# A limit of three gathers in flight on GpSimd's queue

## The chip, the cores and the metric

The kernel runs on one core of a Trainium2 chip. The metric is the device time of one execution in microseconds; lower is better. The time stated before the change is the median of three runs.

## The reference

One layer of an encoder trunk on 512 tokens of width 1024, all in float32. It has two parts.

The mixing part is adaLN, one input projection, eight heads of two-dimensional neighbourhood attention and four heads of differential attention, an output projection, and a residual with layer norm.

The second part is the one that matters here: a retrieval of single-neuron experts by product keys. Each token makes 8 queries (heads), and each query picks its best 16 of 16384 experts. Every expert is one row of 1024 numbers in `expert_down` and one in `expert_up`:

```
s_half = einsum('chpk,pnk->chpn', qc, sub_keys)      # scores against two sets of 128 keys
top_s, top_i = top_k(s_half, 16)                     # 16 best of each half, then 16 best of the 256 sums
g = softmax(best_s)
act = gelu(einsum('chkd,cd->chk', expert_down[expert], xc))
out = einsum('chk,chkd->cd', g * act, expert_up[expert])
```

So for each of 512 tokens, 8 x 16 rows of 4 KB are read from each of the two tables: 537 MB in all. A residual and a layer norm end the layer.

## The kernel before, in words

The 512 tokens lie as 4 tiles of 128 tokens, one token to a partition. The first 310 us or so compute the mixing part. Then the retrieval begins, and its loop runs over 512 slots (`SETS`): 32 heads of tokens (`HEAD_AT`, 4 tiles x 8 heads) times 16 experts. In slot `at`, one expert of each of 128 tokens is handled.

A gather is an indirect DMA that GpSimd issues (line 696): it reads, for each of 128 partitions, the row whose number stands in `expert_idx[:, at]`, 4 KB to a partition, 512 KB in all. Each slot has a down gather and an up gather, 1024 together. `gather_order` (lines 235 to 245) writes their order out: down gathers run ahead, and the up gather of a slot comes 7 down gathers later (`UP_LAG`), 4 at the end. From there on the two kinds mostly alternate.

A gather lands in a place, a buffer of 128 x 1024 numbers (`places`, lines 357 to 361). There are 11 at first, and up to 12 more become free late, when weights that lay there are no longer needed; three of the first are lent only for a time. `place_for` (line 257) chooses for each gather the place whose last user is the oldest. Before a gather is issued, `wait_for_place` (line 665) makes GpSimd wait until that last user is through: VectorE's reduction of a down gather (semaphore `dot_done`), or TensorE's product of an up gather (`up_done`). A landed gather raises its place's semaphore `place_in_use` by 16; `USES` holds how often the place had been filled by then, so a count of 16 x `USES` says that this gather has landed.

What the other engines do for a slot:

- VectorE waits for the down gather, multiplies it by the tokens and sums (line 1545). Between slots it chooses the next head's experts (`choose`), weighs four experts at a time (`weigh`, line 1500) and does steps of layer norms.
- ScalarE applies gelu to four dots at a time (line 1008) and writes, per slot, a diagonal matrix with the 128 tokens' weights (line 1178).
- TensorE waits for that diagonal and for the up gather, and adds the weighted rows with two products of 128x128 by 128x512 (line 954). `SCHEDULE` (line 158) puts steps of queries, key scores, transposes and output projections behind them, one to four to a slot (line 768 is a query's step, line 750 a broadcast of a layer norm's row).
- SyncE loads weights and stores results.

GpSimd has nothing to do in this loop but to issue gathers. Its order around the change: wait for the indices of a new head (line 683), some waits in the first gathers, the norms of the last tile's heads just ahead of gather 11 (line 694), the wait for the place (line 695), the gather (line 696).

Of the kernel before, what the change touches and what calls it, by code (L numbers as in the profile page):

```python
# [80 lines left out]
PLACES = 11  # L81
LENT = {0: 62, 1: 44, 6: 196}
LATE_PLACES = [(0, ("query", (1, 3, 1, 1))), (1, ("query", (1, 3, 2, 2))), (2, ("query", (2, 3, 2, 2)))]
PLACE_SETS = 16
QUARTER = 4
UP_LAG = QUARTER + 3
FIRST_UP = UP_LAG
CLOSE_FROM, CLOSE_LAG = SETS - 4 * QUARTER, QUARTER

# [94 lines left out]
RESIDUAL_AFTER = {12: 0, 16: 1, 28: 2}  # L184
WEIGHED = [QUARTER * (n + 1) for n in range(HEADS * QUARTER - 1)]
STEPS = {}
# [48 lines left out]
def gather_order():  # L235

    order, ups = [], 0
    for at in range(SETS):
        order.append(("down", at))
        for _ in range(2):  # L240
            if at >= FIRST_UP and ups <= at - (UP_LAG if at < CLOSE_FROM else CLOSE_LAG):
                order.append(("up", ups))
                ups += 1
    order += [("up", at) for at in range(ups, SETS)]
    return order


GATHERS = gather_order()
PLACE_OF, LAST_USE, USES = {}, {}, {}
# [7 lines left out]
def place_for(n):  # L257
# [5 lines left out]
    for p in range(PLACES, ALL_PLACES):  # L263
        if not _held[p] and downs >= RELEASED_AT[RELEASED_BY[p]] + PLACE_SETS:
            return p
# [11 lines left out]
def at_head(a, head):  # L277

    return a[:, head * TOPK:(head + 1) * TOPK]
# [17 lines left out]
def build(nc, x, c, w_ada, b_ada, w_in, w_out, na_rpb, t5_bias, lambda_q1, lambda_k1, lambda_q2,  # L297
# [3 lines left out]
    with ctx:  # L301
# [3 lines left out]
        def sem(name):  # L305
            return ctx.enter_context(nc.semaphore(name))
# [165 lines left out]
        place_in_use = [sem(f"place_in_use{i}") for i in range(ALL_PLACES)]  # L472
# [139 lines left out]
        @block.gpsimd  # L612
        def _(pool):
            steps = [0]

            def link(ins):
                steps[0] += 1
                ins.then_inc(pool_step, 1)
                pool.wait_ge(pool_step, steps[0])

            nc.gpsimd.memset(rpb_t, 1.0).then_inc(ones_set, 1)
            link(nc.gpsimd.memset(ident[:, :], 0.0))
            nc.gpsimd.affine_select(out=ident[:, :], in_=ident[:, :], compare_op=ALU.not_equal, fill=1.0,
                                    base=0, pattern=[[-1, P]], channel_multiplier=1).then_inc(consts, 1)
            nc.gpsimd.iota(iota16[:, :], [[1, TOPK]], base=0, channel_multiplier=0,
                           allow_small_or_imprecise_dtypes=True).then_inc(consts, 1)
            link(nc.gpsimd.memset(neg_half, -0.5))
            nc.gpsimd.memset(ones_row[:, :], 1.0).then_inc(consts, 1)

            pool.wait_ge(row_summed, TILES - 2)  # L630
            nc.gpsimd.tensor_scalar(mean4[:, 2:4], x_sums[:, 0, 2:4], -1.0 / D, None, ALU.mult).then_inc(mean_ready, 1)
            pool.wait_ge(sq_summed, TILES - 2)
            link(nc.gpsimd.tensor_scalar(var4[:, 2:4], x_sums[:, 1, 2:4], 1.0 / D, LN_EPS, ALU.mult, ALU.add))
            link(nc.gpsimd.tensor_tensor(rstd4[:, 2:4], var4[:, 2:4], neg_half[:, 2:4], ALU.pow))
            nc.gpsimd.tensor_tensor(shift4[:, 2:4], mean4[:, 2:4], rstd4[:, 2:4], ALU.mult).then_inc(shift_ready, 1)
            pool.wait_ge(x_agg, 2)
            nc.gpsimd.tensor_scalar(mean4[:, 0:2], x_mean_var[:, :, 0], -1.0, None, ALU.mult)
            link(nc.gpsimd.tensor_scalar(var4[:, 0:2], x_mean_var[:, :, 1], LN_EPS, None, ALU.add))
            link(nc.gpsimd.tensor_tensor(rstd4[:, 0:2], var4[:, 0:2], neg_half[:, 0:2], ALU.pow))
            nc.gpsimd.tensor_tensor(shift4[:, 0:2], mean4[:, 0:2], rstd4[:, 0:2], ALU.mult).then_inc(shift_ready, 1)  # L640

            def head_norms(t):

                pool.wait_ge(squares_ready, t + 1)
                if t > 0:
                    pool.wait_ge(mixed_ready, t)
                link(nc.gpsimd.tensor_scalar(var4, head_squares[:, t % 2, :], 1.0 / P, LN_EPS, ALU.mult, ALU.add))  # L647
                nc.gpsimd.tensor_tensor(rstd4, var4, neg_half, ALU.pow).then_inc(rstd_ready, 1)

            def row_norm(n):  # L650

                pool.wait_ge(var_ready, n + 1)
                link(nc.gpsimd.tensor_scalar(ln_var_eps, mean_var[:, 1:2], LN_EPS, None, ALU.add))
                nc.gpsimd.tensor_tensor(ln_rstd, ln_var_eps, neg_half[:, 0:1], ALU.pow).then_inc(rstd_ready, 1)

            head_norms(0)
            row_norm(0)
            row_norm(1)
            head_norms(1)
            head_norms(2)  # L660

            def wait_for_place(gather):

                before = LAST_USE[gather]
                if before is None:
                    if PLACE_OF[gather] >= PLACES:
                        pool.wait_ge(pe_group, INDEX[RELEASED_BY[PLACE_OF[gather]]] + 1)  # L670
                    return
                kind, at = before
                if kind == "down":
                    pool.wait_ge(dot_done, at + 1)
                else:
                    pool.wait_ge(up_done, at + 1)

            last = len(ATT) - 1
            for n, gather in enumerate(GATHERS):
                kind, at = gather  # L680
                place = PLACE_OF[gather]
                if kind == "down" and at % TOPK == 0:
                    pool.wait_ge(idx_ready, at // TOPK + 1)
                if n == 2:
                    pool.wait_ge(pe_group, INDEX[("values", (ATT.index((2, NA_PAIRS - 1)),))] + 1)
                elif n == 3:
                    pool.wait_ge(dve_evac, EVAC[INDEX[("scores", (last, 1))]][1])
                elif n == 6:
                    pool.wait_ge(pe_group, INDEX[("probs_t", (last,))] + 1)
                elif n == 7:  # L690
                    pool.wait_ge(dve_evac, EVAC[INDEX[("values", (last,))]][1])
                    pool.wait_ge(pe_group, INDEX[("values", (last,))] + 1)
                elif n == PLACES:
                    head_norms(TILES - 1)
                wait_for_place(gather)
                nc.gpsimd.indirect_dma_start(  # L696
                    places[place], None, (expert_down if kind == "down" else expert_up)[0],
                    bass.IndirectOffsetOnAxis(expert_idx[:, at:at + 1], 0)).then_inc(place_in_use[place], 16)
# [3 lines left out]
        def _(pe):  # L702
# [116 lines left out]
            for g, (kind, args) in enumerate(FIRST_GROUPS):  # L819
# [31 lines left out]
                elif kind == "ada":  # L851

                    _, i, _ = args
                    pe.wait_ge(ada_summed, i - ADA_FIRST + 3)
                    last = product(ps[:, :], [(ones, ada_sum[:, i % 2, :])])
# [126 lines left out]
        def _(act):  # L982
# [13 lines left out]
            def gate(head):  # L996

                act.wait_ge(idx_ready, head + 1)
                if head >= 2:
                    act.wait_ge(weight_done, (head - 1) * QUARTER)  # L1000
                nc.scalar.activation(gate_exps[:, head % 2, :], at_head(gate_arg, head), ACT.Exp,
                                     accum_out=gate_sum[:, head % 2:head % 2 + 1]).then_inc(gate_done, 1)

            def expert_gelu(head, q):

                lo = q * QUARTER
                act.wait_ge(dot_done, head * TOPK + lo + QUARTER)
                nc.scalar.activation(acts[:, head % 2, lo:lo + QUARTER], at_head(dots, head)[:, lo:lo + QUARTER],  # L1008
# [629 lines left out]
```

## Time and profile before

| | |
|---|---|
| median of 3 runs | 1814.69 us (1808.34 to 1816.06) |
| profiled execution: time, span | 1814.79 us, 1813.0 us |
| TensorE busy | 1483.8 us (82%) |
| VectorE busy | 1117.0 us (62%) |
| GpSimd busy | 985.0 us (54%) |
| ScalarE busy | 438.1 us (24%) |
| DMA rate over the span | 334 GB/s |
| mean granted TensorE clock | 0.948 of full speed |

The span runs from the first to the last instruction; the time is a little longer. Busy time of GpSimd is the time of its gather instructions, not of the transfers that they start. The DMA share is the mean busy share of the core's 16 DMA engines.

### The profile page before, as it was taken

Reading aid. Unit: us, or ns where it says so; the run is one execution under the profiler, and the core shown is the slowest. Engines: PE = TensorE matmul, PEld = TensorE weight load, DVE = VectorE, ACT = ScalarE, POOL = GpSimd, SP = SyncE. Lnnn points to the kernel's source line nnn. Section 1 sums busy time; section 2 is a strip of 40 time slices with the busy share of each in tenths; the row PEclk is TensorE's granted clock in tenths of the full one; section 3 lists DMA queues with packets and bytes.
Section 4 is the critical chain, followed back from the end, with each engine's and each line's share of the span. In section 5 each row is a group of like instructions: output and inputs, shape, how many; then the busy total and the mean of one; then the engine's idle time right before and its main releaser. Section 6 shows DMA issues by size and latency. Waiting matters only on the chain.

```text
span 1813.0 us, 14456 instructions
## 1 busy us (share of the span) xinstructions
PE 1483.8 (82%) x4072; PEld 693.9 (38%) x4072; DVE 1117.0 (62%) x2733; ACT 438.1 (24%) x1119; POOL 985.0 (54%) x1054
## 2 busy tenths in 40 slices
PE   6999989898988998677987987866878777676775
PEld 5444457535433553222433433422434222222222
DVE  5550267886676766676566665846755856766644
ACT  3111345432221322122221212211221211112111
POOL 1000001566666666666566666666666666666663
PEclk9999998999999999997999999988899999999899
DMA  9967402999999999999899999999999999999996
GB/s 309 384 233 117 159 5 56 336 374 357 383 377 383 407 393 377 353 380 359 317 353 409 391 363 373 378 365 372 354 382 362 367 378 357 364 379 377 359 383 247
DMA packets 190905, 606.02 MB, mean 334 GB/s; under 512 B 30929, under 2 KB 31337, under 8 KB 190667
## 3 DMA queue, kind: packets, MB, share of 16 engines
q0 software_dynamic: 147456, 536.94, 77.6%
q1 hardware_dynamic: 42315, 65.35, 11.2%
q10 hardware_dynamic: 1056, 2.82, 0.5%
q8 instruction: 34, 0.56, 0.1%
q14 instruction: 44, 0.36, 0.1%
HBM read 601.69 MB, written 3.34 MB: 334 GB/s over the span
## 4 chain that ended last, share of the span: by engine, by line
PE 35%; POOL 20%; issue 15%; DVE 11%; DMA 11%; another core or an unknown queue 7%; ACT 2%; SPq 1%; POOLq 0%; DVEq 0%
PE pair L954 17%; POOL big L696 15%; PE pair L706 9%; POOL region_v L696 5%; DMA region_v<-in_expert_up,expert_idx 3%; DVE big L1545 3%; PE pair L768 3%; DMA big<-in_expert_up,expert_idx 3%; DMA big<-in_expert_down,expert_idx 2%; PE pair L794 2%; DVE region_v L1545 1%; DMA region_v<-in_expert_down,expert_idx 1%; PE pair L733 1%; PE pair L813 1%
## 5 line engine op out<-in xcount | busy, mean ns | idle before, releaser
L954 PE MATMUL pair<-big 128*128 128x512 f32 x1460 | 732.2, 629 | 183.4 <-issue 84.8
L1545 DVE CUSTOM_DVE_ANT_0 big<-big,pair 128x1024 f32<-128x1024 f32 x368 | 446.9, 1219 | 266.2 <-DMA big<-in_expert_down,expert_idx 164.6
L954 PEld LDWEIGHTS pair<-big 128*128 128x128 f32 x1460 | 268.8, 197 | 568.3 <-issue 528.1
L696 POOL DMA_INDIRECT big<-in_expert_up,expert_idx x365 | 347.5, 952 | 210.3 <-issue 97.0
L696 POOL DMA_INDIRECT big<-in_expert_down,expert_idx x368 | 349.3, 949 | 166.0 <-issue 99.1
L954 PE MATMUL pair<-region_v,big 128*128 128x512 f32 x548 | 279.8, 635 | 72.5 <-issue 41.0
L1178 ACT ACTIVATE big<-ident,big 128x128 f32<-128x128 f32 x512 | 163.6, 390 | 344.4 <-issue 147.7
L1545 DVE CUSTOM_DVE_ANT_0 region_v<-region_v,pair 128x1024 f32<-128x1024 f32 x135 | 164.2, 1220 | 83.9 <-DMA region_v<-in_expert_down,expert_idx 57.8
L954 PEld LDWEIGHTS pair<-region_v,big 128*128 128x128 f32 x548 | 102.7, 200 | 211.6 <-issue 205.1
L696 POOL DMA_INDIRECT region_v<-in_expert_down,expert_idx x135 | 128.3, 951 | 60.0 <-issue 36.3
L1008 ACT ACTIVATE big<-big 128x4 f32<-128x4 f32 x128 | 26.2, 205 | 552.9 <-issue 296.0
L696 POOL DMA_INDIRECT region_v<-in_expert_up,expert_idx x137 | 129.2, 943 | 54.5 <-issue 36.5
L768 PE MATMUL pair<-big 128*128 128x256 f32 (+1 forms) x640 | 145.0, 345 | 15.2 <-issue 12.4
L706 PE MATMUL pair<-big 128*128 128x512 f32 (+1 forms) x368 | 151.5, 568 | 0.0
L768 PEld LDWEIGHTS pair<-big 128*128 128x128 f32 x640 | 106.8, 195 | 103.5 <-issue 100.6
L647 POOL TENSOR_SCALAR small<-x_sums 128x4 f32<-128x4 f32 x4 | 0.8, 196 | 258.4 <-ACT big L1058 258.4
L706 PEld LDWEIGHTS pair<-big 128*128 128x128 f32 x368 | 69.6, 193 | 79.9 <-issue 79.6
L1047 ACT ACTIVATE big<-pair 128x512 f32<-128x512 f32 (+2 forms) x74 | 32.6, 452 | 228.2 <-remote 174.5
L1500 DVE SCALAR_TENSOR_TENSOR big<-big 128x4 f32<-128x4 f32 x128 | 28.6, 223 | 74.4 <-ACT big L1008 45.8
L794 PE MATMUL pair<-big 128*128 128x512 f32 x128 | 63.5, 596 | 2.6 <-issue 1.7
L1459 DVE CUSTOM_DVE_ANT_1 big<-pair,big 128x256 f32<-128x256 f32 x32 | 12.2, 420 | 60.3 <-PE pair L813 60.3
L1008 ACT ACT_TABLE_LOAD x38 | 48.8, 1283 | 0.7
(161 smaller groups left out, 1141.9 us busy)
## 6 DMA issues: line engine op xcount, KB each, us to landing
big<-in_w_ada SPq DMA_DIRECT2D x8, 2048.0 KB, 21.9
big<-in_w_in SPq DMA_DIRECT2D x5, 2048.0 KB, 13.1
big<-in_w_ada SPq DMA_DIRECT2D x16, 512.0 KB, 11.9
big<-in_w_query SPq DMA_DIRECT2D x4, 2048.0 KB
big<-in_expert_down,expert_idx POOLq DMA_INDIRECT x368
big<-in_expert_up,expert_idx POOLq DMA_INDIRECT x365
big<-in_w_out SPq DMA_DIRECT2D x2, 2048.0 KB
big<-na_scr SPq DMA_DIRECT2D x24, 128.0 KB, 4.9
```

What stands on the lines that cost most here:

```text
L696: nc.gpsimd.indirect_dma_start(places[place], None, (expert_down if kind == "down" else expert_up)[0], bass.IndirectOffsetOnAxis(expert_id ...
L706: last = nc.tensor.matmul(ps, a, b, start=(i == 0), stop=(i == len(pairs) - 1))
L733: last = nc.tensor.matmul(bank[b], h_t[:, k, b * P:(b + 1) * P], w_slot[ADA_FIRST][:, k, :], start=(k == 0), stop=(k == KB - 1))
L768: return nc.tensor.matmul(ps[:, 0:n * P], w_slot[query_slot(c, first)][:, k, b * P:(b + 1) * P], src, start=(k == 0), stop=(k == KB - 1))
L794: return nc.tensor.matmul(ps[:, :], src, w_slot[OUT_SLOT[s]][:, k, :], start=(k == 0), stop=(k == KB - 1))
L813: last = nc.tensor.matmul(ps[:, at * OCTET:(at + n) * OCTET], qk_t[rows, q_at, t * P:(t + 1) * P], qk_t[rows, k_at, first * OCTET:(first + ...
L954: last = nc.tensor.matmul(pair[t % 2][:, s * HALF:(s + 1) * HALF], diag[:, j, :], places[place][:, s * HALF:(s + 1) * HALF], start=(h == 0 ...
L1008: nc.scalar.activation(acts[:, head % 2, lo:lo + QUARTER], at_head(dots, head)[:, lo:lo + QUARTER], ACT.Gelu).then_inc(gelu_done, 1)
L1047: nc.scalar.activation(dst, ps, ACT.Copy).then_inc(act_evac, 1)
L1178: nc.scalar.activation(diag[:, j, :], ident[:, :], ACT.Copy, scale=weights[:, head % 2, j:j + 1]).then_inc(diag_done, 1)
L1500: v.scalar_tensor_tensor(out=weights[:, k, lo:lo + QUARTER], in0=gate_exps[:, k, lo:lo + QUARTER], scalar=gate_sum[:, k:k + 1], in1=acts[: ...
L1545: v.tensor_tensor_reduce(out=places[place], in0=places[place], in1=u_cur[:, :], scale=1.0, scalar=0.0, op0=ALU.mult, op1=ALU.add, accum_ou ...
```

## The change

From gather 11 on, GpSimd waits, behind the wait for the place, until the third gather in front in `GATHERS` has landed.

```
 PLACE_SETS = 16
+IN_FLIGHT = 3
 QUARTER = 4
...
                 wait_for_place(gather)
+                if n >= PLACES:
+                    landed = GATHERS[n - IN_FLIGHT]
+                    pool.wait_ge(place_in_use[PLACE_OF[landed]], 16 * USES[landed])
                 nc.gpsimd.indirect_dma_start(
```

## Rows read from the trace of the kernel before

**Rows 1.** The page: the gathers' DMA queue, and the engines' busy time.

```profile
PE 1483.8 (82%) x4072; PEld 693.9 (38%) x4072; DVE 1117.0 (62%) x2733; ACT 438.1 (24%) x1119; POOL 985.0 (54%) x1054
...
q0 software_dynamic: 147456, 536.94, 77.6%
```

**Rows 2.** Windows: stretch; busy us of PE, PEld, DVE, ACT, POOL; clock, DMA share, GB/s.

```profile
335.40:1791.30 1455.90, 1168.86 (x2835) 511.99 (x2835) 943.19 (x2306) 326.82 (x848) 961.22 (x1013) 0.95 0.97 371
...
1400.00:1600.00 200.00, 142.69 (x282) 51.34 (x283) 127.11 (x318) 39.62 (x111) 133.19 (x142) 0.96 0.97 371
```

**Rows 3.** Timeline, GpSimd: gather 11 and the last. Start, duration, idle before.

```profile
335.44 1.06 POOL L696 DMA_INDIRECT x_sb<-in_expert_down,expert_idx  x1 [0.20 <-issue]
...
1791.26 0.94 POOL L696 DMA_INDIRECT big<-in_expert_up,expert_idx  x1 [0.30 <-issue]
```

**Rows 4.** Timeline, GpSimd, from 1050 us: a restart after a wait.

```profile
1050.03 0.94 POOL L696 DMA_INDIRECT big<-in_expert_up,expert_idx  x1 [2.88 <-remote]
1051.27 0.93 POOL L696 DMA_INDIRECT big<-in_expert_down,expert_idx  x1 [0.30 <-issue]
```

**Rows 5.** Chain of waits, whole run: pieces from issue to landing (start, duration).

```profile
1007.66 6.55 DMA big<-in_expert_down,expert_idx
...
1051.27 5.00 DMA big<-in_expert_down,expert_idx
...
1615.23 4.26 DMA big<-in_expert_up,expert_idx
...
1654.94 5.13 DMA region_v<-in_expert_up,expert_idx
```

**Rows 6.** Timeline, GpSimd, around 1615 and 1654 us.

```profile
1615.23 0.94 POOL L696 DMA_INDIRECT big<-in_expert_up,expert_idx  x1 [4.86 <-PE pair L954]
...
1652.14 1.25 POOL L696 DMA_INDIRECT big<-in_expert_up,expert_idx  x1 [2.77 <-remote]
1653.70 0.94 POOL L696 DMA_INDIRECT big<-in_expert_down,expert_idx  x1 [0.31 <-issue]
1654.94 0.94 POOL L696 DMA_INDIRECT region_v<-in_expert_up,expert_idx  x1 [0.30 <-issue]
```

**Rows 7.** Timeline, VectorE and GpSimd, 342 to 345 us.

```profile
342.70 1.22 DVE L1545 CUSTOM_DVE_ANT_0 big<-big,pair 128x1024 f32<-128x1024 f32 x1
...
344.20 0.93 POOL L696 DMA_INDIRECT big<-in_expert_up,expert_idx  x1 [2.60 <-DVE big L1545]
```

**Rows 8.** Windows: five just after a restart, and one (1060) of unbroken issues.

```profile
1105.90:1111.10 5.20, 5.20 (x16) 2.71 (x15) 5.10 (x11) 0.93 (x3) 3.98 (x5) 1.00 0.92 295
...
1051.70:1056.90 5.20, 4.25 (x12) 1.80 (x10) 1.64 (x3) 2.98 (x5) 3.98 (x5) 1.00 0.93 303
1060.00:1065.00 5.00, 3.78 (x11) 1.71 (x10) 4.61 (x17) 1.28 (x4) 3.78 (x5) 1.00 1.00 393
729.80:735.00 5.20, 2.43 (x6) 0.88 (x5) 2.38 (x9) 1.28 (x4) 3.95 (x5) 0.87 0.92 326
...
1469.30:1473.50 4.20, 4.20 (x9) 1.54 (x7) 2.11 (x9) 1.28 (x4) 3.29 (x4) 0.80 0.89 280
...
872.50:877.70 5.20, 5.20 (x16) 2.73 (x15) 2.25 (x9) 0.89 (x3) 3.98 (x5) 1.00 0.91 320
```

**Rows 9.** Chain of waits near the end: the last five slots on TensorE.

```profile
1792.66 8.84 PE pair L954 x20
```

**Rows 10.** The page's DMA issues: weight loads of the queries (one before the loop).

```profile
big<-in_w_query SPq DMA_DIRECT2D x4, 2048.0 KB
```

**Rows 11.** Timeline, TensorE: a usual slot, and a slow one from 858 us.

```profile
858.81 3.78 PE L954 MATMUL pair<-big 128*128 128x512 f32 x4
862.52 3.78 PE L750 MATMUL pair<-mods,ones_row 1*128 1x512 f32 x4
...
1003.17 0.59 PE L768 MATMUL pair<-big 128*128 128x256 f32 x2
...
1003.94 1.96 PE L954 MATMUL pair<-region_v,big 128*128 128x512 f32 x4 [0.17 <-DMA region_v<-in_expert_up,expert_idx]
```

More of the change, by code:

```diff
@@ L84 @@
 PLACE_SETS = 16
+IN_FLIGHT = 3
 QUARTER = 4
@@ L695, in _ @@
                 wait_for_place(gather)
+                if n >= PLACES:
+                    landed = GATHERS[n - IN_FLIGHT]
+                    pool.wait_ge(place_in_use[PLACE_OF[landed]], 16 * USES[landed])
                 nc.gpsimd.indirect_dma_start(
```

## The prediction

> **What bounds the kernel now.** I read the page first: the DMA queue of the gathers (software_dynamic) carries 536.94 MB of the 606 MB moved and takes 77.6% of 16 engines' span, while TensorE is busy 82% [rows 1]. Then the windows: between gather 11, the first that the new wait touches, and the last one, 1455.9 us long, the DMA share is 0.97 and the rate 371 GB/s [rows 2]. So this stretch, four fifths of the run, goes at the pace of the gathers. The first and the last of its 1013 issues on GpSimd stand at 335.44 and 1791.26 us [rows 3]: 1455.8 / 1012 = 1.439 us from issue to issue. GpSimd itself needs less: undisturbed, two issues are 1.24 us apart, 0.94 of them the instruction [rows 4]. 1012 x 1.24 = 1255 us, so about 200 us are waits for a place that a reduction or a matmul still held; after each wait a row of issues follows at 1.24 us.
>
> How many gathers are under way matters now. The chain of waits has a piece from the start of a gather's issue to its landing: in the middle of an undisturbed run of issues it is 6.55 us [rows 5]. At one issue each 1.24 us that is 6.55 / 1.24 = 5.3 gathers in flight. After a wait for a place the queue is emptier and the pieces are shorter: 5.00 us for the second gather after the pause of 2.88 us at 1050.03, 5.13 us for the third after the pause of 2.77 us at 1652.14 (the two ahead of it were issued 2.80 and 1.24 us before, less than any landing takes, so it is the third in flight), and 4.26 us, the shortest I found in the chain, for the first after the pause of 4.86 us at 1615.23 [rows 4 to 6].
>
> **The change part by part.** It removes nothing, moves nothing, and adds 1013 waits on GpSimd, of about no time when already satisfied. Gather n, from n = 11 on, is issued when gather n-3 has landed. The waits by place stay. No more than three gathers are then in flight, where the rows show 5.3. What is queued behind the wait on GpSimd is only the later gathers (its last other work, the head norms, stands ahead of gather 11's wait), and VectorE's reductions and TensorE's products wait for these.
>
> The new pace comes from a loop: landing of n-3, issue of n, landing of n, with three gathers sharing it. Its period per gather is T = (reaction + time from issue to landing) / 3. The reaction is read where a gather waited for VectorE: the reduction begun at 342.70 ended 1.22 later at 343.92, the gather began at 344.20, so 0.28 us [rows 7]. The time to landing with two others in flight is bounded by the rows above.
> - Lower end: 4.26 us, the first after a long pause, T = 4.54 / 3 = 1.51 us.
> - Upper end: 5.13 us, the third after a pause with the others issued close ahead of it, T = 5.41 / 3 = 1.80 us. In the new loop the two ahead lie a whole T and two T before, so it queues less.
> - A second reading is the rate in the first microseconds after a pause, when two to four gathers are under way. Five such windows, each begun 1.65 to 2.45 us after the restart, moved 295, 303, 326, 320 and 280 GB/s, 305 on average, where a deep stretch moved 393 [rows 8]. At 0.524 MB a gather that is 524.3 / 305 = 1.72 us, between 1.61 and 1.87 us. The DMA share stays 0.89 to 0.93 in them: the engines look busy at the lower rate.
>
> The middle of the first two is 1.66, the second reading 1.72 (it holds the ramp from an empty queue, which lowers the rate, and ends with four in flight, which raises it). I take T = 1.70 us.
>
> The Trainium skill, "DMA: Bandwidth & Descriptors", section "Anatomy of one DMA — SWDGE (gpsimd) path", gives 2.0 us plus bytes / 436e3 for one DMA. For 524288 bytes that is an estimate of 3.20 us, with the issue's 0.94 4.14 us, close under the shortest row's 4.26. By the page alone T would be (4.14 + 0.28) / 3 = 1.47 us and the time, by the sum below, about 1844 us: it says nothing of gathers that slow each other down.
>
> The sum: start of the stretch 335.4, plus 1012 x 1.70 = 1720.4, gives the last issue at 2055.8. Its landing 5.0 later, then the last slot's product: before, the last five slots took 8.84 us, 1.8 us each, and the span ended 11.5 us after them (1813.0 - 1792.66 - 8.84) [rows 9]. 2055.8 + 5.0 + 1.8 + 11.5 = 2074.1. SyncE's loads share the engines: three weights loads of 2 MB and about 1 MB of x fall in the stretch [rows 10]; if they cost their full time it is 7.3 MB / 371 GB/s = 20 us, if they fit in the freed capacity nothing; I take 10. Span 2084, and the profiled run's time lay 1.8 us over its span (1814.79 against 1813.0): 2086 us. That run's own time is 0.1 above the median of 1814.69, so nothing is corrected.
>
> **What hides under it.** 200 us of place waits vanish rather than add: 11 places less 3 in flight leave 8 gathers, 8 x 1.70 = 13.6 us, between a landing and the reuse of its place. TensorE's slot of two gathers takes 1.96 us for the products and 0.59 for two steps of a query [rows 11], 2.55 together, and is given 3.40. VectorE is busy 943 of 1456 us and will be of 1720 [rows 2]. Where TensorE was slow, around 860 us, the slot's products took 3.78 us and a broadcast step beside it 3.78 [rows 11]; four such slots run over by some 4 us each, which the 13.6 us just about cover. The clock should stay up for the most part: TensorE's share will be 1169 / 1720 = 68%, and with 71% (142.69 of 200 us) in a late stretch it was granted 0.96 of full speed [rows 2]. Were this cover gone, a slot would cost up to 7.6 us in place of 3.4.
>
> **The rivals.**
> - No queueing: evenly spaced gathers land as fast as the shortest row, T = 1.51. 335.4 + 1528 + 18.3 + 1.8 = 1884 us. For it: much of the 5.13 may come from the bunching of issues, which the loop ends. Against: the rate after pauses. 18%.
> - Engines run dry: each of the 16 must drain its part and idle until the next issue's descriptors come, at every gather rather than once after a pause. T goes as in the worst window, 1.87: 335.4 + 1892 + 18.3 + 10 + 1.8 = 2258 us. For it: the 280 GB/s. Against: two others are always queued. 14%.
> - Not slower: what a gather needs when the queue is short falls under 3 x 1.439 - 0.28 = 4.04 us, from which the loop is as quick as now, since it also takes the 200 us of place waits out. This decides in GpSimd's loop alone; at 3.9 us T = 1.39 and the time 335.4 + 1407 + 18 + 2 = 1762 us. For it: the present pace contains the pauses, and the data rate of a deep queue (524.3 / 393 = 1.33 us) would allow it. Against: no landing in the chain was under 4.26 us. 8%.
> - The wait never holds, since gather n-3 has always landed: 1815 us. With 6.55 us to landing and issues 1.24 us apart, it holds nearly everywhere. 2%.
> - The forecast, T from 1.6 to 1.8, 58%.
>
> **How the numbers follow.** The forecast's own range is 1985 to 2190 us. For 8 in 10 it is widened by part of the no-queueing case and of the dry case: 1900 to 2220 us. A measurement of this kernel tells about 0.5% from no change. Faster by more than that needs T under 1.43: 0.07. Within it: 0.03, the case of a wait without effect and the edge at 1.44. Slower: 0.90.
>
> **What would show it.** GpSimd's gathers should stand about 1.7 us apart through the stretch, in place of runs at 1.24 with pauses of 3 to 5 us, and what ends their idle time should be DMA landings; waits for TensorE and VectorE ahead of them should be nearly gone. The pieces from issue to landing should be 4.3 to 5.1 us. The rate should be about 524.3 / 1.70 = 308 GB/s at a DMA share still near 0.9. TensorE should wait for the up gathers at nearly every slot. It is wrong if the gathers stand under 1.45 us apart, or if gathers are seen waiting for places as before, or if TensorE's clock falls for long stretches so that its products, not the landings, set the pace.

## The result, and the profile after

The changed kernel takes 2370.77 us (median of 9 runs, 2354.73 to 2374.21) against 1812.94 us (10 runs). The ratio is 1.307, with a 95% interval of 1.304 to 1.309. The direction was forecast, with 0.90 for slower; the size was not. At 2371 us the kernel lies above the range of 1900 to 2220 us, and the loss of 558 us is twice the 271 that I had worked out.

The page of the changed kernel (busy us and share of the span, DMA busy tenths and GB/s in 40 slices, then the gathers' queue, then the engines' shares of the chain of work that ended last):

```profile
span 2377.1 us, 15438 instructions
...
PE 1612.6 (68%) x4072; PEld 709.1 (30%) x4072; DVE 1128.6 (47%) x2733; ACT 437.4 (18%) x1119; POOL 976.9 (41%) x1054
...
DMA  9853168888887888788887888888788788888886
GB/s 329 305 161 124 19 225 272 268 271 264 286 286 257 263 267 266 255 270 268 286 268 259 266 266 274 261 269 270 259 269 268 259 265 265 263 263 270 261 271 210
...
q0 software_dynamic: 147456, 536.94, 69.4%
...
DMA 65%; PE 17%; issue 12%; DVE 3%; POOL 2%; ACT 1%; POOLq 0%; SPq 0%; DVEq 0%; ACTq 0%
```

The gathers move the same 536.94 MB, but from the seventh slice to the last but one they run at 255 to 286 GB/s, where the stretch ran at 371 before [rows 2]. Of the chain, 65% are DMA pieces, nearly all of them from a gather's issue to its landing. TensorE is busy 68% of the span, VectorE 47%; neither is the bound.

The same stretch, gather 11 to the last gather, in one window (stretch; busy us of PE, PEld, DVE, ACT, POOL; clock, DMA share, GB/s), and the first and the last of its issues on GpSimd:

```profile
338.30:2358.70 2020.40, 1299.38 (x2834) 527.93 (x2834) 953.72 (x2301) 329.04 (x853) 953.02 (x1013) 0.91 0.82 267
```

```profile
338.26 1.06 POOL L700 DMA_INDIRECT x_sb<-in_expert_down,expert_idx  x1 [2.62 <-DMA region_v<-in_expert_up,expert_idx]
...
2358.66 0.94 POOL L700 DMA_INDIRECT big<-in_expert_up,expert_idx  x1 [1.15 <-PE pair L958]
```

It answers to [rows 2] and [rows 3]: 2020.4 us for 1012 intervals are 1.996 us a gather, against 1.439. All of the loss lies here: 2020.4 - 1455.8 = 565 us, and the stretch starts 2.9 us later (338.3 against 335.4) and ends 18.4 us before the end of the span instead of 21.7.

The chain of waits shows the loop itself (start us, us, what; "POOLq L699" is GpSimd's added wait, "issue" time without a wait):

```profile
1202.42 4.96 DMA region_v<-in_expert_down,expert_idx
1207.38 0.02 issue
1207.40 0.02 POOLq L699
1207.42 0.72 issue
1208.14 6.34 DMA big<-in_expert_up,expert_idx
1214.49 0.02 issue
1214.51 0.02 POOLq L699
1214.53 0.72 issue
1215.25 4.99 DMA big<-in_expert_down,expert_idx
1220.23 0.02 issue
1220.26 0.02 POOLq L699
1220.28 0.72 issue
1221.00 4.97 DMA region_v<-in_expert_up,expert_idx
```

A gather is issued at 1202.42 and lands at 1207.38. The added wait is passed at once, and then 0.72 us go by until the next gather starts at 1208.14. From landing to issue it is 0.76 us, each time. The issues between show that each of these pieces is the third gather behind the one before (timeline of GpSimd):

```profile
1202.42 0.94 POOL L700 DMA_INDIRECT region_v<-in_expert_down,expert_idx  x1 [2.03 <-DMA region_v<-in_expert_up,expert_idx]
1203.77 0.94 POOL L700 DMA_INDIRECT big<-in_expert_up,expert_idx  x1 [0.41 <-PE pair L958]
1205.24 1.22 POOL L700 DMA_INDIRECT big<-in_expert_down,expert_idx  x1 [0.54 <-issue]
1208.14 0.94 POOL L700 DMA_INDIRECT big<-in_expert_up,expert_idx  x1 [1.68 <-DMA region_v<-in_expert_down,expert_idx]
```

All gathers of the line that have a landing in the view of its instructions:

```profile
DMA to landing us min/median/max: 4.2/5.2/6.7
```

The view has a landing only where all updates of a semaphore are recorded, here for 55 of the 1024 gathers. Read from the semaphores' updates in the same trace for 994 of them, the median is 5.17 and the mean 5.18 us, so the few stand for the rest.

So three gathers share 5.2 us to landing and 0.8 us of reaction: (5.2 + 0.8) / 3 = 2.0 us.

### The profile page after: what moved, and what is told of

Read it like the earlier page. It is cut to its first block, busy times and chain, and to the rows that moved or that the text cites. A ratio compares the mean times of both kernels' runs of the same rounds, so it can differ in the third digit from the quotient of the medians.

```text
span 2377.1 us, 15438 instructions
## 1 busy us (share of the span) xinstructions
PE 1612.6 (68%) x4072; PEld 709.1 (30%) x4072; DVE 1128.6 (47%) x2733; ACT 437.4 (18%) x1119; POOL 976.9 (41%) x1054
## 3 DMA queue, kind: packets, MB, share of 16 engines
q0 software_dynamic: 147456, 536.94, 69.4%
## 4 chain that ended last, share of the span: by engine, by line
DMA 65%; PE 17%; issue 12%; DVE 3%; POOL 2%; ACT 1%; POOLq 0%; SPq 0%; DVEq 0%; ACTq 0%
DMA big<-in_expert_up,expert_idx 26%; DMA big<-in_expert_down,expert_idx 21%; DMA region_v<-in_expert_up,expert_idx 10%; PE pair L710 7%; DMA region_v<-in_expert_down,expert_idx 7%; PE pair L958 6%; POOL big L700 1%; PE pair L737 1%; DMA x_sb<-in_expert_up,expert_idx 1%; POOL region_v L700 1%; PE pair L772 1%; PE pair L817 1%; PE pair L798 1%; PE pair L910 1%; DMA big<-in_w_ada 1%
## 5 line engine op out<-in xcount | busy, mean ns | idle before, releaser
L958 PE MATMUL pair<-big 128*128 128x512 f32 x1460 | 814.4, 687 | 513.2 <-DMA big<-in_expert_up,expert_idx 462.9
L958 PEld LDWEIGHTS pair<-big 128*128 128x128 f32 x1460 | 276.7, 209 | 972.9 <-issue 848.2
L700 POOL DMA_INDIRECT big<-in_expert_up,expert_idx x365 | 342.2, 937 | 370.4 <-DMA big<-in_expert_down,expert_idx 148.3
L958 PE MATMUL pair<-region_v,big 128*128 128x512 f32 x548 | 302.6, 680 | 195.0 <-DMA region_v<-in_expert_up,expert_idx 171.1
L710 PE MATMUL pair<-big 128*128 128x512 f32 (+1 forms) x368 | 151.0, 566 | 0.0
L772 PEld LDWEIGHTS pair<-big 128*128 128x128 f32 x640 | 111.4, 203 | 99.3 <-issue 95.6
L710 PEld LDWEIGHTS pair<-big 128*128 128x128 f32 x368 | 69.1, 192 | 79.9 <-issue 79.6
L798 PE MATMUL pair<-big 128*128 128x512 f32 x128 | 66.1, 616 | 0.9 <-ACT big L1051 0.9
L1383 DVE SCALAR_TENSOR_TENSOR big<-big,small 128x512 f32<-128x512 f32 x56 | 42.1, 752 | 2.0
L1549 DVE DVE_READ_ACCUMULATOR2_ANT big<- 128x1 f32 x512 | 42.3, 83 | 0.0
```

The source lines that it names most:

```text
L700: nc.gpsimd.indirect_dma_start(places[place], None, (expert_down if kind == "down" else expert_up)[0], bass.IndirectOffsetOnAxis(expert_id ...
L710: last = nc.tensor.matmul(ps, a, b, start=(i == 0), stop=(i == len(pairs) - 1))
L772: return nc.tensor.matmul(ps[:, 0:n * P], w_slot[query_slot(c, first)][:, k, b * P:(b + 1) * P], src, start=(k == 0), stop=(k == KB - 1))
L798: return nc.tensor.matmul(ps[:, :], src, w_slot[OUT_SLOT[s]][:, k, :], start=(k == 0), stop=(k == KB - 1))
L958: last = nc.tensor.matmul(pair[t % 2][:, s * HALF:(s + 1) * HALF], diag[:, j, :], places[place][:, s * HALF:(s + 1) * HALF], start=(h == 0 ...
L1383: last = v.scalar_tensor_tensor(out=acc, in0=w[:, k, :], scalar=c_exp[:, k:k + 1], in1=acc, op0=ALU.mult, op1=ALU.add)
```

## The experiments

The theory after the result: the pace is T = (time to landing + reaction) / N for a cap of N gathers, as long as that is over what the kernel needs otherwise. The time to landing is the DMA path's own, and the reaction depends on the order of the two waits. The rivals: the added instruction costs time at every gather; a rate of 2.0 us a gather that a short queue imposes whatever the latency; traffic of the compute engines that slows the landings. T below is always last issue less that of gather 11, over 1012, from the timelines.

### The cap at 8, 4 and 2

```
-IN_FLIGHT = 3
+IN_FLIGHT = 8        # and 4, and 2
```

> The wait stands on the 8th gather in front, which with 5 or so in flight has nearly always landed. Loop theory (the pace is (time from issue to landing + reaction)/3 and the wait itself is free when satisfied): within 1% of before, 1800 to 1825 us, gathers 1.24 us apart between pauses. Rival (each added wait is an instruction of its own after which the gather starts 0.72 us late, at every gather): gathers 0.94 + 0.72 = 1.66 us apart and about 2040 us.

Measured: 1822.88 us, ratio 1.004 (1.002 to 1.006). The added wait is there at each gather and costs next to nothing when it is satisfied. The rival of a fixed price per wait, 2040 us, is out.

> Wait on the 4th gather in front. Loop theory: landing after 5.7 us (queue one deeper) plus 0.76 us of reaction, over 4: T = 1.61 us, 335 + 1012*1.61 + 20 = about 1985 us. Rival (the pace is set by engines that run dry, 2.0 us a gather unless the queue is deep, not by the loop's latency): above 2150 us.

Measured: 2030.89 us, T = 1.651. The theory said 1985 us: it was right in kind, and 46 us low. From the chain of this run:

```profile
1194.20 5.86 DMA big<-in_expert_down,expert_idx
...
1200.82 5.94 DMA big<-in_expert_down,expert_idx
...
1209.20 5.50 DMA big<-in_expert_up,expert_idx
...
1218.72 5.90 DMA big<-in_expert_up,expert_idx
```

Their mean is 5.80, and (5.80 + 0.8) / 4 = 1.65. The view of all gathers has no landing for this run; from the semaphores' updates in its trace, the mean of 909 gathers is 5.80 too.

> Wait on the 2nd gather in front. Loop theory: landing after 4.6 us plus 0.76, over 2: T = 2.68 us and about 3070 us. If a gather's landing grew with the number in flight in proportion (a rate limit of 2.0 us each), T would stay near 2.0 to 2.2 and the time under 2600 us.

Measured: 3029.7 us, T = 2.638, with these landings:

```profile
DMA to landing us min/median/max: 4.0/4.4/7.8
```

(4.4 + 0.8) / 2 = 2.6. A gather takes 0.8 us less to land with one beside it than with two, not a third less, so the loop's latency sets the pace and no fixed rate. The theory had said 3070 us.

### The order of the two waits

```
-                wait_for_place(gather)
                 if n >= PLACES:
                     landed = GATHERS[n - IN_FLIGHT]
                     pool.wait_ge(place_in_use[PLACE_OF[landed]], 16 * USES[landed])
+                wait_for_place(gather)
```

> The same two waits as in the changed kernel, the landing's written ahead of the place's. In the trace of the changed kernel the landing's wait is an instruction of its own and the gather starts 0.72 us after it, where a gather that carries its wait itself starts 0.28 us after its release. If the order in the text decides which wait the gather carries, the reaction falls by 0.48 us, T by 0.16, and the time to about 2215 us. If it doesn't, nothing changes: 2370 us, with 0.72 us as before.

Measured: 2256.43 us, 114 us less than with the waits as the change has them; T = 1.874. Now the place's wait is the instruction of its own (POOLq L675, L677 in the chain) and the gather carries the landing's wait. A piece of the chain, and GpSimd's timeline from its start:

```profile
1202.17 6.00 DMA big<-in_expert_down,expert_idx
```

```profile
1202.17 0.94 POOL L700 DMA_INDIRECT big<-in_expert_down,expert_idx  x1 [0.30 <-DMA big<-in_expert_up,expert_idx]
1204.37 0.94 POOL L700 DMA_INDIRECT big<-in_expert_up,expert_idx  x1 [1.26 <-DMA big<-in_expert_down,expert_idx]
1207.16 0.94 POOL L700 DMA_INDIRECT big<-in_expert_down,expert_idx  x1 [1.85 <-DMA big<-in_expert_up,expert_idx]
1208.42 0.94 POOL L700 DMA_INDIRECT big<-in_expert_up,expert_idx  x1 [0.32 <-DMA big<-in_expert_up,expert_idx]
```

```profile
DMA to landing us min/median/max: 4.8/5.3/6.1
```

The gather of 1202.17 lands at 1208.17, and the third behind it starts at 1208.42, 0.25 us later. T gives the same size: 3 x 1.874 - 5.3 = 0.32 us of reaction, against 3 x 1.996 - 5.2 = 0.79. Of the two waits the gather carries the one written first; the other becomes an instruction of its own. A landing's wait that stands alone is answered after 0.76 us (0.72 from the wait's own end to the gather), one that the gather carries after about 0.3. The semaphores' updates in the two traces, for the gathers that a landing released, give medians of 0.76 and 0.26 us.

In this run the place's wait, standing alone, is recorded 0.21 us ahead of the gather:

```profile
1322.12 0.02 POOLq L675
1322.13 0.21 issue
1322.35 5.44 DMA big<-in_expert_up,expert_idx
```

That is no price of such a wait. The place was already free, and by the updates the record starts 0.03 us (median) after the landing that the gather itself waits for. What a place's wait costs when it stands alone and ends last is seen at the caps of six below. The landings came 0.1 us later than with the change's order, which gave back a part of the gain; the queue is fuller now, which may be why. The expected 2215 us leaves that out.

### One gather at a time

> Wait on the gather just in front: one in flight, so it measures a lone gather. From the fits so far (4.48 us to landing at two, 5.17 at three, 5.74 at four) about 4.1 to 4.3 us to landing plus 0.8 of reaction: T = 5.0 us, 335 + 1012*5.0 + 20 = about 5410 us. If a lone gather needed the 5.0 us that I took for three, T would be 5.8 and the time 6200 us.

Measured: 5479.9 us, T = 5.058.

```profile
DMA to landing us min/median/max: 4.0/4.3/7.9
```

A lone gather lands 4.3 us after its issue, and T less that is 0.76 us, the reaction of the chain. I had guessed 5410. TensorE's mean granted clock was 0.638 of full speed in this run, and it cost nothing that T would show.

### The cap at 5

> Wait on the 5th gather in front. Loop theory: landing 6.1 us plus 0.8, over 5: T = 1.38 as a floor, with the place waits of the kernel before on top: 1830 to 1880 us, and the cap holds for part of the gathers. Rival (a shallower queue without the deepest backlogs shortens the stalls behind it): at or under 1810 us.

Measured: 1840.22 us, against 1809.79 for the kernel before beside it, a ratio of 1.017 from single runs. The theory's floor plus the old place waits holds, at the low end of what I gave; there is no gain from shorter backlogs.

### Shorter rows

```
-                    places[place], None, (expert_down if kind == "down" else expert_up)[0],
+                    places[place][:, 0:HALF], None, (expert_down if kind == "down" else expert_up)[0].rearrange("n (a d) -> (n a) d", a=2),
```

> Cap of three as in the changed kernel, but each gather brings 2 KB rows in place of 4 KB (the table seen as rows of half the width; products and reductions use the first half, so it computes something else). If the time to landing is mostly fixed (instruction, start, receipt), it falls only by the bytes and their queueing: to 3.9 to 4.4 us, T = 1.55 to 1.75, time 1920 to 2125 us. If the landing were a matter of bytes (three gathers sharing a rate), it would nearly halve: T about 1.25 (the issue's own pace) and about 1620 to 1700 us.

The same row numbers pick only from the first half of each table here.

Measured: 3680.46 us, and no verdict on the pace: TensorE was the bound from start to end. In this run every matmul took over twice its usual time, those of the mixing part too, though nothing of them was changed (line, engine, mean ns after the busy us; 566 ns for L710 in the changed kernel's page):

```profile
L958 PE MATMUL pair<-big 128*128 128x512 f32 x1460 | 1785.9, 1431 | 0.0
...
L710 PE MATMUL pair<-big 128*128 128x512 f32 (+1 forms) x368 | 411.9, 1345 | 0.0
```

Its landings could still be read: 3.5 us in the median, though mostly with fewer than three in flight. The same kernel was run again:

> The same kernel as in the run before with rows of 2 KB, whose products took more than twice their usual time from the first microsecond on and hid the gathers' pace; its landings came after 3.46 us. If TensorE runs as usual now: with 3.5 to 3.9 us to landing at three in flight, T = 1.43 to 1.57 and 1800 to 1945 us; by bytes alone about 1650 us.

Measured: 1890.45 us, T = 1.516, TensorE as usual. With 268.50 MB instead of 536.94 through the gathers' queue, 3T less the reaction is at most 4.548 - 0.79 = 3.76 us to landing (an estimate), against 5.2. That is below the 3.9 to 4.4 us of the first expectation: half the bytes take at least 1.4 us off the landing, and 1.7 if the 3.5 us of the run before hold. On a straight line, an estimate from these two sizes, that leaves 1.8 to 2.3 us (3.5 or 3.76 less another 1.7 or 1.4) that no byte pays for, and about 3 us of data and queueing behind the two others. So I had the fixed part too large, and a landing is not a matter of bytes alone either, for then it would have halved. 3.76 is an upper bound, since the chain of this run has pieces of TensorE too; the semaphores' updates in its trace give 3.5 us in the median of 483 gathers, so the lower of each pair is the better figure.

### Less work on the other engines

```
-                    v.tensor_tensor_reduce(out=places[place], in0=places[place], in1=u_cur[:, :], scale=1.0,
+                    v.tensor_tensor_reduce(out=places[place][:, 0:64], in0=places[place][:, 0:64], in1=u_cur[:, 0:64], scale=1.0,
...
+                    wide = HALF if h == 0 and j == 0 else 64
-                    last = nc.tensor.matmul(pair[t % 2][:, s * HALF:(s + 1) * HALF], diag[:, j, :],
-                                            places[place][:, s * HALF:(s + 1) * HALF],
+                    last = nc.tensor.matmul(pair[t % 2][:, s * HALF:s * HALF + wide], diag[:, j, :],
+                                            places[place][:, s * HALF:s * HALF + wide],
```

> Cap of three, gathers as in the changed kernel, but VectorE's reductions read 64 of 1024 columns, and TensorE's products 64 of 512 but for the first of each tile (it computes something else). If the landing's 5.2 us comes from the DMA path alone: unchanged, 2355 to 2385 us. If the engines' traffic on the buffers slows the landings (my 4.8 us came from moments in which they stood idle): 2250 us or less, with 4.8 us to landing.

Measured: 2373.08 us, unchanged, with the same median landing:

```profile
DMA to landing us min/median/max: 4.6/5.2/6.4
```

```profile
1400.00:1800.00 400.00, 172.55 (x548) 124.24 (x548) 83.19 (x463) 61.60 (x163) 192.43 (x203) 0.50 0.82 267
```

VectorE's busy time in this stretch is 83 us instead of the changed kernel's 188, the DMA rate the same 267 GB/s. The compute engines neither slow the landings nor set the pace. This falsifies the rival. TensorE was granted 0.50 of full speed here, the lower of its two levels, and the time did not move; but most of its products were cut to an eighth, so this doesn't show that the full work would have fitted at that level.

### Caps of five and six as candidates

Both with the landing's wait written first, as in the order experiment.

> Cap of six with the landing's wait written first. A candidate to beat the kernel before: the loop's floor (6.1 + 0.3)/6 = 1.07 us lies under the issue's own 1.24, so it holds only where a backlog has built up. Theory: nothing is gained, since a backlog costs only latency that the places cover: 1808 to 1825 us, within 0.5% of before. Rival (trimming the backlogs of 10 to 15 us to landing lets the consumers go on earlier and saves some of the 200 us of place waits): under 1800 us.

Measured: 1849.62 us, ratio 1.015 (1.010 to 1.020). Slower, by more than either theory had.

> Cap of five with the landing's wait first. The cap of five as the change writes it ran 1840 us, with landings after 5.75 us on average. With a reaction of 0.3 in place of 0.8: the floor is (5.8 + 0.3)/5 = 1.22, under the issue's pace: 1815 to 1830 us. If the reaction is not what the 1.4% are made of: 1840 again.

Measured: 1847.64 us in a single run, against 1840.22 for the cap of five in the change's order. Against the kernel before beside each of them, that is 1.015 and 1.017: no difference that single runs could show, and nothing gained by the shorter reaction. At five the landing's wait is not what holds the gathers for most of the time.

> Cap of six with the waits in the changed kernel's order, beside the run that had them swapped and was 1.5% slower than before. If the cap of six itself costs (backlogs are worth having): again 1.010 to 1.020. If the swap costs (the place's wait, which in the kernel before the gather carries itself, then comes late at each pause): 1.000 to 1.007, like the cap of eight at 1.004.

Measured: 1840.64 us, ratio 1.006 (1.004 to 1.008). The cap of six costs 0.6%, like the cap of eight's 0.4%, and the swapped order about 0.9% more. The two traces show what the swap does where a place's wait ends last. This is the same gather in both, the one of [rows 7]: first with the waits in the change's order, where the gather carries the place's wait, then swapped, where that wait stands alone (VectorE and GpSimd, timelines):

```profile
343.95 1.22 DVE L1549 CUSTOM_DVE_ANT_0 big<-big,pair 128x1024 f32<-128x1024 f32 x1
345.45 0.94 POOL L700 DMA_INDIRECT big<-in_expert_up,expert_idx  x1 [2.69 <-DVE big L1549]
```

```profile
343.73 1.22 DVE L1549 CUSTOM_DVE_ANT_0 big<-big,pair 128x1024 f32<-128x1024 f32 x1
345.74 0.94 POOL L700 DMA_INDIRECT big<-in_expert_up,expert_idx  x1 [3.34 <-DVE big L1549]
```

From the reduction's end it is 345.45 - 345.17 = 0.28 us when the wait is carried and 345.74 - 344.95 = 0.79 when it stands alone. So the half microsecond is not the landing's: in these traces the wait that ends last is answered about 0.5 us later where it stands alone, whether it waits for an engine or for a landing. With the change's order at six, 84 us of GpSimd's waits for gathers are put down to a place's last user and 32 us to landings, with 101 us more whose releaser the view does not name. So the swap probably puts the dear form on the wait that ends last more often. That this accounts for the whole 0.9% is not shown. No version here beats the kernel before, and from a cap of five on they are all within 2% of it.

## Why the prediction was wrong

**What bounds it: right.** The gathers were named as the bound and the new loop as what would replace the issue's pace. The experiments bear the form out for N from 1 to 4:

| cap | gather 11 to last issue, us | to landing, us | reaction, us | their sum / N | T measured |
|---|---|---|---|---|---|
| 1 | 5118.9 | 4.3 | 0.76 | 5.06 | 5.058 |
| 2 | 2669.4 | 4.4 | 0.8 | 2.60 | 2.638 |
| 3 | 2020.4 | 5.2 | 0.8 | 2.00 | 1.996 |
| 3, order swapped | 1896.9 | 5.3 | 0.3 | 1.87 | 1.874 |
| 4 | 1671.2 | 5.8 | 0.8 | 1.65 | 1.651 |

(0.76 is the chain's; 0.8 is the 3 x 1.996 - 5.2 of the cap of three, which holds the few gathers that start later still. The 0.3 of the swapped order stands between the 0.25 of the gather shown and the 0.32 of its T. The landings are measured in the same runs as T, so the rows show that nothing but the loop sets the pace, not that a landing can be foretold; the times forecast for 1, 2 and 4 were 1.3 to 2.3% off.)

**The reaction: the step that failed.** I took 0.28 us from a gather that waited for VectorE [rows 7]. That gather carried its only wait. The change gives each gather a second one, written behind the first, which becomes an instruction ahead of it; the gather starts 0.72 us after that, 0.76 after the landing. Swapping the two, with nothing else changed, took most of this term back. The reaction was 0.79 instead of 0.28: 0.51 / 3 x 1012 = 172 us. I had priced the wait at about nothing when satisfied, which the cap of eight confirms, and had not asked what it costs when it is the one that holds. No row that I had chosen showed such a pair. The trace of the kernel before has one: TensorE's products of 858.81 [rows 11] end at 862.59 and release a gather with a single wait, and those of 866.23 end at 870.01 and release one that opens a head, so that it also waits for the head's indices (written first) and the place's wait stands alone.

```profile
862.87 0.94 POOL L696 DMA_INDIRECT big<-in_expert_down,expert_idx  x1 [3.31 <-PE pair L954]
...
866.23 3.78 PE L954 MATMUL pair<-big 128*128 128x512 f32 x4
...
870.79 0.94 POOL L696 DMA_INDIRECT big<-in_expert_down,expert_idx  x1 [5.75 <-PE pair L954]
```

That is 0.28 us for the one and 0.78 for the other. With 5.13 us to landing and 0.78 of reaction T would have been 1.97 and the time about 2359 us.

**The time to landing: mis-sized.** T = 1.70 implies 3 x 1.70 - 0.28 = 4.82 us; the median was 5.2, which makes 0.38 / 3 x 1012 = 128 us. The row of a third gather in flight, 5.13 us [rows 5], had been close, and I went below it by arguing that evenly spaced gathers queue less. They are spaced unevenly, 1.35 to 2.9 us apart in the timeline above, and spacing does not help much: the median gather still took 5.2 us.

The rest of the sum held: 18.4 us from the last issue to the end against 18.3, the start 2.9 us later. The 10 us for SyncE's loads are already inside the measured T. 2084 + 172 + 128 + 3 - 10 = 2377, the span.

**The second reading, by rate: low.** 1.72 us from windows after a restart [rows 8] compares with 1.996. In these windows GpSimd issued at 1.24 us and never had to wait for a landing, so they hold no reaction at all, and go up to four in flight; the cap of four had T = 1.65.

**What hides under it: right.** VectorE's and TensorE's work stayed off the path. I had feared for the 13.6 us of cover if TensorE's clock fell for long; in the stretch it was granted 0.91 of full speed. The long waits for places vanished. What GpSimd's waits put down to TensorE is mostly the 107 waits of the second line below, none over 1.9 us, against up to 5.7 us before. The gather at 1203.77 in the timeline above is such a one, and its 0.41 us of idle time lie within the 0.72 us that follow its separate wait:

```profile
POOL big L700 <- DMA big<-in_expert_up,expert_idx: 247.8, 189, 5.0
...
POOL big L700 <- PE pair L958: 99.5, 107, 1.9
```

The forecast of 308 GB/s at a share near 0.9 came out as 267 at 0.82.

**The rivals.** No queueing (1884 us) is refuted: landings grow from 4.3 to 5.8 us with the number in flight. Not slower needed under 4.04 us; a lone gather takes 4.3. Engines that run dry came nearest in its number, 2258 us, but for another reason. The DMA engines do stand idle, 18% of the time (a share of 0.82), and they take more busy time for a gather: share x 524.3 / rate is 0.97 x 524.3 / 371 = 1.37 us before [rows 2] and 0.82 x 524.3 / 267 = 1.61 after. But they were waiting for the loop, not the loop for them: with three in flight both times, the order of the waits alone moved the pace from 1.996 to 1.874 us.

**The rule of the Trainium skill** ("DMA: Bandwidth & Descriptors", "Anatomy of one DMA — SWDGE (gpsimd) path") gave an estimate of 4.14 us for a gather by itself with its issue. The cap of one measured 4.3, so the trace agrees within 4% for a lone gather; with two others in flight 5.2 was measured, which it does not speak of.

**The range** used 1.87 us as its worst pace. That capped the reaction and the landing together at 3 x 1.87 = 5.61 us; the two readings from the trace before, 5.13 and 0.78, already sum to 5.91, and the run had 3 x 1.996 = 5.99.

## What to carry to other kernels

A cap on transfers in flight turns a rate into a loop: its period is (issue to landing + landing to next issue) / N, and the second term has to be read where a wait of the same kind is answered. A second wait ahead of an indirect DMA on GpSimd was an instruction of its own here: nearly free when already met, but where it ended last the gather followed 0.76 to 0.79 us after the event, and 0.25 to 0.3 us where the DMA carried it. So write first the wait that usually ends last, and measure: the landing's at a cap of three (114 us gained), the place's at a cap of six (the same swap cost 0.9%). To keep these gathers at the kernel's own pace, five or more had to be in flight; below that each one less cost more than the one before (1.65, 2.00, 2.64, 5.06 us a gather at 4, 3, 2 and 1).

## What was unexpected of the hardware

- The DMA engines need more busy time for the same bytes when fewer gathers are queued: 1.37 us a gather before, 1.61 at a cap of three. Over 400 us in the middle of the run with a cap of two, the share was 0.67 at 198 GB/s, 1.77 us a gather. So the DMA share overstates how near the engines are to their limit.

```profile
1000.00:1400.00 400.00, 243.15 (x370) 86.42 (x370) 145.64 (x343) 51.28 (x128) 141.81 (x151) 0.73 0.67 198
```

- In one run TensorE's matmuls took 1345 to 1431 ns instead of 566 to 687 for the whole run, while the granted clock was recorded as 1.000 throughout. The same kernel ran normally the next time. What it was stays open; it shows that the clock record alone does not vouch for TensorE's speed, and that a line which no edit touched (here L710) is the place to check.
